# A decoder layer on one core: weight sums one unit ahead, the f split moved to the front, a fused closing LayerNorm, and TensorE's unit loop written out

### Which function is being tuned?

```python
# D_MODEL 2048, FFN_HIDDEN 5632, h has 576 rows that count (512 + 64)
h = layer_norm(ALPHA * x + mixed @ w_out, ln_mix_g, ln_mix_b)
f = (silu(h @ w_ffn_gate) * (h @ w_ffn_up)) @ w_ffn_down
return layer_norm(ALPHA * h + f, ln_ffn_g, ln_ffn_b)

def layer_norm(x, g, b):
    mu = x.mean(-1)
    var = square(x - mu).mean(-1)
    return (x - mu) * rsqrt(var + 1e-5) * g + b
```

### What does the change do?

There are four parts. Sums 0, 1 and 2 of a unit's weights are made during the unit before it (behind its products 5 and 6), sum 3 one product earlier than before; for that DVE's last lap is written out. In the down stage the quarter of f that belongs to a row block is split ahead of the block's own weights and additions, on ACT and on DVE. The closing LayerNorm is two fused instructions on DVE for each tile, (y - mean) * gain and then times 1/deviation plus bias; ACT's pass over the tile and POOL's share of the bias are gone. And TensorE's loop over the laps is a Python loop, so that the 42 units are 42 copies in the program.

```diff
@@ -596,8 +592,7 @@
 
 
             for tt, (t0, n) in enumerate(TT):
-                sp_.wait_ge(y_biased_a, tt + 1)
-                sp_.wait_ge(y_biased_b, tt + 1)
+                sp_.wait_ge(y_done, tt + 1)
                 dst = O["y_s"].rearrange("b t d -> (b t) d") if tt == 4 else O["y_p"][0, t0:t0 + n, :]
                 sp_.dma_start(dst, yo[0:n, tt, :]).then_inc(y_out, 16)
             sp_.wait_ge(y_out, 16 * len(TT))
@@ -1021,7 +1016,7 @@
             for par in range(2):
                 for j in range(PROD):
                     product(par, par, j, ring_slot(par * PROD + j), first=(par == 0))
-            with pe.Fori(0, LAPS) as i:
+            for i in range(LAPS):
                 for n in range(LAP):
                     for par in range(2):
                         for j in range(PROD):
@@ -1439,11 +1434,11 @@
             def downs(b0, f_count, gs, q_free):
 
                 with act.Fori(0, DN) as r:
-                    for q in range(SLOTS):
-                        hi_d(r + (b0 + 1), q)
                     act.wait_ge(f_in[gs], f_count)
                     act.wait_ge(piece_used, q_free)
                     act.copy(fh[gs][:, bass.ds(r, 1), :], f_raw[gs][:, bass.ds(r, 1), :]).then_inc(f_hi, 1)
+                    for q in range(SLOTS):
+                        hi_d(r + (b0 + 1), q)
 
             act.wait_ge(product_done, UNITS * PROD)
             downs(B_FFN, 16, 1, B_FFN * 4)
@@ -1470,11 +1465,6 @@
             for tt, (t0, n) in enumerate(TT):
                 act.wait_ge(y_var, tt + 1)
                 act.activation(small[0:n, 80 + tt:81 + tt], small[0:n, 90 + tt:91 + tt], ACT.Sqrt).then_inc(y_dev, 1)
-            for tt, (t0, n) in enumerate(TT):
-                act.wait_ge(y_scale, tt + 1)
-                act.activation(yo[0:n, tt, :], yo[0:n, tt, :], ACT.Identity, bias=small[0:n, 110 + tt:111 + tt],
-                               scale=small[0:n, 80 + tt:81 + tt]).then_inc(y_normed, 1)
-
 
         @block.vector
         def _(dve):
@@ -1839,8 +1829,13 @@
                 a11, a21, a12, a22 = raw_[:, 0, :, 0:P], raw_[:, 0, :, P:], raw_[:, 1, :, 0:P], raw_[:, 1, :, P:]
                 if n == 0:
                     dve.wait_ge(unit_in[par], sets)
-                elif n in (2, 3):
-                    dve.wait_ge(w_sum, u * 4 + (0, 0, 1, 3)[n])
+                    if not isinstance(u, int) or u > 0:
+                        dve.wait_ge(unit_lo, u * PROD - 2)
+                elif n == 2:
+                    dve.wait_ge(w_sum, u * 4 + 1)
+                elif n == 3:
+                    dve.wait_ge(w_sum, u * 4 + 3)
+                    dve.wait_ge(unit_lo, u * PROD + 3)
                 out, x, y = ((t1[:, :, :], a21, a22), (a21, a11, a21), (t2[:, :, :], t1[:, :, :], a11),
                              (t2[:, :, :], t2[:, :, :], a12))[n]
                 dve.tensor_tensor(out, x, y, ALU.add).then_inc(w_sum, 1)
@@ -1878,17 +1873,17 @@
                 dve.wait_ge(block_done, u * 4 + 4)
                 dve.tensor_tensor(cu[:, :, :], cg[:, :, :], cu[:, :, :], ALU.mult).then_inc(f_ready, 1)
 
-            def unit(u, par, slots, sets, before):
+            def unit(u, par, slots, before, next_sets):
 
                 for j in range(PROD):
-                    if j == 1:
-                        weight_sum(u, par, 0, sets)
-                        weight_sum(u, par, 1)
-                    elif j == 2:
-                        weight_sum(u, par, 2)
-                    elif j == 3:
+                    weight_lo(u, par, j, slots[j])
+                    if j == 2:
                         weight_sum(u, par, 3)
-                    weight_lo(u, par, j, slots[j])
+                    elif j == 5 and next_sets is not None:
+                        weight_sum(u + 1, 1 - par, 0, next_sets)
+                        weight_sum(u + 1, 1 - par, 1)
+                    elif j == 6 and next_sets is not None:
+                        weight_sum(u + 1, 1 - par, 2)
                     before(j)
 
             for r in range(KT):
@@ -1925,7 +1920,10 @@
             weight_lo(0, 0, 4, 0)
             operand_lo(6, b21, 7)
             weight_lo(0, 0, 5, 0)
+            weight_sum(1, 1, 0, 32)
+            weight_sum(1, 1, 1)
             weight_lo(0, 0, 6, 0)
+            weight_sum(1, 1, 2)
 
             def after_gate(u):
                 return lambda j: [block(u, 0, n) for n in ((0, 1), (2,), (3,), (), (), (), ())[j]]
@@ -1938,15 +1936,21 @@
                         f_make(u, m)
                 return at_step
 
-            unit(1, 1, [ring_slot(PROD + j) for j in range(PROD)], 32, after_gate(0))
-            with dve.Fori(0, LAPS) as i:
+            unit(1, 1, [ring_slot(PROD + j) for j in range(PROD)], after_gate(0), 2 * 32)
+
+            def lap(i, last=False):
                 for n in range(LAP):
                     m = i * LAP + (n + 1)
                     for par in range(2):
                         v = 2 * (n + 1) + par
                         u = lap_unit(i, n, par)
-                        unit(u, par, [(v * PROD + j) % RING for j in range(PROD)], m * 32 + 32,
-                             after_gate(u - 1) if par else after_up(u - 1, m - 1))
+                        unit(u, par, [(v * PROD + j) % RING for j in range(PROD)],
+                             after_gate(u - 1) if par else after_up(u - 1, m - 1),
+                             None if last and n == LAP - 1 and par else m * 32 + (32 + 32 * par))
+
+            with dve.Fori(0, LAPS - 1) as i:
+                lap(i)
+            lap(LAPS - 1, last=True)
 
             def lo_d(b, q):
                 lo(b, q, to=wl_d, of=raw_d, high=wh_d)
@@ -1975,21 +1979,21 @@
                 return dve.tensor_tensor(y, y, gl(q % 2), ALU.add)
 
             for r in range(DN):
+                f_rest(1, r, KP + r + 1)
                 dve.wait_ge(h_in[r % 2], 16 * (r // 2 + 1))
                 for q in range(SLOTS):
                     dve.wait_ge(piece_used, (B_FFN + r) * 4 + (q + 1))
                     dve.scalar_tensor_tensor(out=halves(yb[:, r * 4 + q, :]), in0=halves(h_rows[r % 2][:, q, :]), scalar=ALPHA,
                                              in1=gl(q % 2), op0=ALU.mult, op1=ALU.add).then_inc(g_free[q % 2], 1)
                     lo_d(B_FFN + r + 1, q)
-                f_rest(1, r, KP + r + 1)
 
             def downs(b0, gs, f_count):
                 with dve.Fori(0, DN) as r:
                     b = r + b0
+                    f_rest(gs, r, r + (f_count + 1))
                     for q in range(SLOTS):
                         add(b, q, bass.ds(r * 4 + q, 1)).then_inc(g_free[q % 2], 1)
                         lo_d(b + 1, q)
-                    f_rest(gs, r, r + (f_count + 1))
 
             with dve.Fori(0, DOWN_LOOPS) as i:
                 b0 = i * (2 * DN) + (B_FFN + DN)
@@ -2016,18 +2020,15 @@
                 c.link(dve.bn_aggr(small[0:n, 100 + 2 * tt:102 + 2 * tt], ostats[0:n, tt, :]))
                 dve.tensor_scalar(small[0:n, 90 + tt:91 + tt], small[0:n, 101 + 2 * tt:102 + 2 * tt], LN_EPS, None,
                                   ALU.add).then_inc(y_var, 1)
-            for tt, (t0, n) in enumerate(TT):
+                if tt == 0:
+                    dve.wait_ge(gain_in, 32)
+                dve.scalar_tensor_tensor(out=yo[0:n, tt, :], in0=yo[0:n, tt, :], scalar=small[0:n, 100 + 2 * tt:101 + 2 * tt],
+                                         in1=g_row[0:n, :], op0=ALU.subtract, op1=ALU.mult).then_inc(y_gained, 1)
                 dve.wait_ge(y_dev, tt + 1)
                 c.link(dve.reciprocal(small[0:n, 80 + tt:81 + tt], small[0:n, 80 + tt:81 + tt]))
-                dve.scalar_tensor_tensor(out=small[0:n, 110 + tt:111 + tt], in0=small[0:n, 100 + 2 * tt:101 + 2 * tt], scalar=-1.0,
-                                         in1=small[0:n, 80 + tt:81 + tt], op0=ALU.mult, op1=ALU.mult).then_inc(y_scale, 1)
-            dve.wait_ge(gain_in, 32)
-            for tt, (t0, n) in enumerate(TT):
-                dve.wait_ge(y_normed, tt + 1)
-                dve.tensor_tensor(yo[0:n, tt, :], yo[0:n, tt, :], g_row[0:n, :], ALU.mult).then_inc(y_gained, 1)
                 dve.wait_ge(y_gained, tt + 1)
-                dve.tensor_tensor(yo[0:n, tt, POOL_COLS:], yo[0:n, tt, POOL_COLS:], b_row[0:n, POOL_COLS:], ALU.add)\
-                    .then_inc(y_biased_a, 1)
+                dve.scalar_tensor_tensor(out=yo[0:n, tt, :], in0=yo[0:n, tt, :], scalar=small[0:n, 80 + tt:81 + tt],
+                                         in1=b_row[0:n, :], op0=ALU.mult, op1=ALU.add).then_inc(y_done, 1)
 
 
         @block.gpsimd
@@ -2241,10 +2242,6 @@
             pool.wait_ge(piece_used, 4 * B_LAST)
             for row, name in ((g_row, "ln_ffn_g"), (b_row, "ln_ffn_b")):
                 pool.dma_start(row[:, :], I[name].to_broadcast([P, D])).then_inc(gain_in, 16)
-            for tt, (t0, n) in enumerate(TT):
-                pool.wait_ge(y_gained, tt + 1)
```

(8 more changed lines are left out.)

### Where does the old version spend its time?

One profiled execution on the slowest core, in us unless ns is written; L12 is line 12 of the kernel. 1 busy time (PEld: TensorE's weight loads), 2 busy tenths in 40 slices (PEclk: granted clock), 3 DMA queues, 4 the chain that ended last, 5 costly groups with the idle time before them and its releaser, 6 DMA issues.

```text
span 2835.8 us, 48502 instructions
## 1 busy us (share of the span) xinstructions
PE 2592.2 (91%) x18737; PEld 2495.3 (88%) x18737; DVE 1527.0 (54%) x2176; ACT 889.8 (31%) x1445; POOL 343.5 (12%) x330
## 2 busy tenths in 40 slices
PE   6999999999999973999999898989899999999994
PEld 5989898988889963998999898989899999999994
DVE  6334343435665456665656565666666444444446
ACT  4223232224432233333333333333334222222223
POOL 4102121113330560000000000000000000000002
PEclk9999999999999986999999999999999999999997
DMA  5223232331222221233332232332334433333331
GB/s 159 85 83 106 84 104 88 101 99 53 64 58 77 74 94 61 98 106 98 98 107 98 89 108 86 98 107 98 107 98 145 147 95 109 92 98 94 91 106 69
DMA packets 326520, 271.85 MB, mean 96 GB/s; under 512 B 11472, under 2 KB 310944, under 8 KB 324912
## 3 DMA queue, kind: packets, MB, share of 16 engines
q1 hardware_dynamic: 309904, 208.70, 24.1%
q0 software_dynamic: 15760, 55.76, 5.7%
q10 hardware_dynamic: 688, 4.85, 0.5%
HBM read 236.69 MB, written 33.03 MB: 95 GB/s over the span
## 4 chain that ended last, share of the span: by engine, by line
PE 78%; DVE 11%; ACT 5%; issue 4%; POOL 1%; DMA 0%; DVEq 0%; ACTq 0%; POOLq 0%
PE G L634 20%; PE G L622 17%; PE G L1017 15%; PE A L1017 13%; PE G L648 7%; ACT uh L1352 3%; DVE t L1846 2%; PE A L754 1%; DVE unit_raw L1846 1%; ACT lg L1216 1%; DVE cu L1879 1%; PE A L712 1%; DVE yo L2027 1%; PE A L708 1%; PE A L741 1%
## 5 line engine op out<-in xcount | busy, mean ns | idle before, releaser
L1017 PE MATMUL G<-oph,uh 128*128 128x288 f32 x1232 | 379.7, 308 | 125.6 <-DVE ul L1854 64.2
L634 PE MATMUL G<-fh,wh_d 128*128 128x288 f32 x1408 | 421.0, 299 | 26.7 <-DVE fl L1969 26.7
L634 PE MATMUL G<-fl,wh_d 128*128 128x288 f32 x1408 | 419.3, 298 | 0.0
L634 PE MATMUL G<-fh,wl_d 128*128 128x288 f32 x1408 | 416.6, 296 | 0.0
L1486 DVE TENSOR_TENSOR wl<-raw,wh 128x512 fp32r<-128x512 f32 x200 | 164.0, 823 | 419.7 <-ACT wh L1077 419.4
L1017 PE MATMUL G<-opl,uh 128*128 128x288 f32 x1232 | 372.8, 303 | 0.0
L1017 PE MATMUL G<-oph,ul 128*128 128x288 f32 x1232 | 371.4, 301 | 0.0
L1017 PE MATMUL A<-oph,uh 128*128 128x288 f32 x1232 | 366.7, 298 | 0.0
L1017 PE MATMUL A<-opl,uh 128*128 128x288 f32 x1232 | 363.5, 295 | 0.0
L1017 PE MATMUL A<-oph,ul 128*128 128x288 f32 x1232 | 362.2, 294 | 0.0
L1017 PEld LDWEIGHTS G<-oph,uh 128*128 128x128 f32 x1232 | 240.5, 195 | 134.8 <-DVE ul L1854 70.5
(11 more groups left out here) (275 smaller groups left out, 4806.3 us busy)
## 6 DMA issues: line engine op xcount, KB each, us to landing
unit_raw<-in_w_ffn_gate SPq DMA_DIRECT2D x44, 1024.0 KB, 6.4
unit_raw<-in_w_ffn_up SPq DMA_DIRECT2D x44, 1024.0 KB, 6.4
raw_d<-in_w_ffn_down SPq DMA_DIRECT2D x176, 256.0 KB, 2.7
raw<-in_w_in SPq DMA_DIRECT2D x168, 256.0 KB, 2.9
raw<-in_w_out SPq DMA_DIRECT2D x64, 256.0 KB, 2.7
f_dram<-cu POOLq DMA_DIRECT2D x22, 576.0 KB, 4.1
f_raw<-f_dram POOLq DMA_DIRECT2D x11, 1152.0 KB, 6.6
states<-in_state_ret POOLq DMA_DIRECT2D x32, 256.0 KB, 4.7
```

Source lines behind the costliest of these rows:

```text
L634: mm = pe.matmul(G[:, q % 2, n, 0:NL], w[:, q, k, :], x[gs][:, k, n * NL:(n + 1) * NL], start=one, stop=(k == KP - 1 and w is wl_d))
L1017: mm = pe.matmul(out, w[slot][:, k, :], x[:, k, :], start=(one and k == 0 and n == 0), stop=(k == HK - 1 and n == 2), skip_group_check=True)
```

### What were the times without the change?

| what | us |
|---|---|
| time, median of 3 runs | 2845.28 |
| the profiled execution, its time | 2837.38 |
| the profiled execution, its span | 2835.8 |
| PE busy over the span | 2592.2 (91%) |
| DVE busy over the span | 1527.0 (54%) |
| ACT busy over the span | 889.8 (31%) |
| unit stage from 1147 to 2190: PE / DVE / ACT busy | 985.7 / 653.2 / 376.9 |
| DMA engines, mean busy share from 1147 to 2190 | 0.31 |
| inside the second lap of the loop, 1309.0 to 1315.8: PE busy | 0.13 of 6.80 |
| down stage from 2190 to 2736: PE busy | 519.3 of 546.0 |
| closing LayerNorm: first aggregate of its statistics starts | 2796.87 |
| its multiplication by the gain, 128x2048, before and beside POOL's addition | 2.29 and 5.1 |
| last store is issued | 2831.19 |
| one weight sum, 128x1024 | 1.22 |

### What did the forecast say?

TensorE was taken to bound the stages the change touches, so its standing or slow time counts. Gains of 74 (unit stage), 27 (down stage) and 7.5 (closing LayerNorm) sum to about 108 us: 2737 us, range 2721 to 2763.

### Faster or slower?

New time over old: 0.9566, so faster.

The changed kernel takes 2721.7 us (median of 4 runs, 2720.7 to 2724.6) against 2845.6 for the kernel before (4 runs on the same chip). The ratio is 0.9566, with a 95% interval of 0.9549 to 0.9582: 124 us less.

What follows compares the result with a forecast made beforehand.

Steps and rivals of the forecast that it cites:

- The unit stage: Units 1 to 43 on TensorE: 1043.0 us where 963.8 are needed; a gain of 74 us was forecast.
- 75 of 79 us of excess: Unit stage: 79 us over 43 units of 22.41; 75 to be gained, less 1 for a sum.
- the turn of the loop: Unit stage: the pair across the loop's end takes 54.0 us, TensorE standing with old inputs; six turns vanish in straight code.
- VectorE's late queue: Unit stage: pairs take 46.5 us, 1.7 over 44.8, as the next copy comes late; moving three sums gives 3.4 slack.
- The 1 us for a sum on the front's path: Front of the unit stage: 1 us taken off the 75 gained, for a sum landing on that path.
- The down stage: Ten groups take 542.7 us against 506.9; the f split at the front removes the waits, gaining 27 of 36.
- 0.9 us a group for loop code: Down stage: about 0.9 us a group kept back for loop code hidden by the waits, so 27 of 36 gained.
- The closing LayerNorm: End of kernel: POOL and DVE slow each other; ten fused passes of 2.3 us end the kernel at 2828.3, gaining 7.5.
- The way to the other side: Unit stage: straight code must be fetched, TensorE pauses 6.8 us once per unit, about 2980 us; chance of slower 0.03.

### Why was the prediction right, and where it was off?

The prediction said 2737 us, a gain of 108, in a range from 2721 to 2763. The kernel before takes 2845.6 us and the changed one 2721.7. The direction and the mechanisms were right; one term was too small. The time lies 0.7 us inside the lower edge of the range, and that it is not outside is luck.

**The main cause.** TensorE bounded both stages, and the change took away three kinds of standstill on it. Put in alone (the kernel before took 2844.8 us beside these), TensorE's unit loop written out gained 46.5 us (2798.3), the f split at the front of each row block 45.5 (2799.4), and the fused closing LayerNorm 7.9 (2837.0). All but the straight code gave 2767.4; less the two other parts measured alone, the early weight sums are worth about 24 us, a difference and not a run of its own. Its trace bears that out: 1019.9 us for units 1 to 43 against 1043.0. In the trace of the changed kernel TensorE works through these units and ten groups of the down stage without waiting: 971.0 and 506.7 us, against 1043.0 and 542.7.

**The unit stage: right in mechanism and size.** The forecast took 75 of 79 us of excess over units of 22.41 us; the trace shows 72.0: 39.4 of stops at the six turns, 18.0 of pauses in the other pairs and 14.7 of matmuls at the lower clock. The 7 us that stay are in units of 22.58 us. Of the two sources named, the turn of the loop was TensorE's own affair: with only that loop written out the pair across a turn fell from 54.0 to 46.6 us, while the other engines went on turning there; with all the rest of the change and the loop put back the stop was still 6.6 us. The loss per turn is the stop of 6.0 to 7.0 us and the slow matmuls behind it, where the clock is granted at 0.50 (1.2 GHz) for 3.0 to 5.4 us and a unit takes 24 to 25 us for 22.5. The other source, VectorE's late queue, cost 1.2 us of pause in each pair; with the sums made one unit ahead it is gone, loop or no loop. The 1 us for a sum on the front's path was right too: the front of the stage is 0.7 us longer in three of four profiled executions with the new order; in the fourth, that of the changed kernel, it is 3.4 us longer, with more matmuls at the lower clock.

**The down stage: right in mechanism, too small.** This is the term that was off. Ten groups took 542.7 us where ten of 50.69 would take 506.9, so the waits for the last quarter of f cost 36 us. The forecast kept 0.9 us a group for loop code that these waits were thought to hide, and took 27. Measured alone, the part gained 45.5, which is 18.5 more. First, there was nothing to hide: with the waits gone ten groups ran in 506.7 us without a gap, their loops included, so the 9 us kept back were gained as well. Second, the wait's full price was read from one execution. Behind gaps of the same length the clock fell in some cases and not in others: ten groups took 542.7 us in the profiled execution of before, and 550.0 and 552.9 in two other kernels with the same down stage, with the same sum of gaps (26.4 to 26.5 us in all three) and more slow matmuls. That also is most of the difference between the 116.8 us that the two spans show and the 124 that the timed runs show: the profiled execution of before was, at 2837.4 us, one of the fast ones.

**The closing LayerNorm: right.** Forecast 7.5, measured 7.9 alone and 8.7 in the trace. VectorE's multiplication took 5.1 us because it stood until GpSimd's addition ended; alone it took 2.29, and the fused passes take 2.35.

**The way to the other side did not come about.** The forecast's strongest case against itself was that straight code has to be fetched and that TensorE then pauses once per unit as at a turn, near 2980 us. No unit paused: each takes 22.58 us, against 22.52 inside a loop. The argument against it was that within a lap, which is straight code, no such stop appeared, and it held.

**What stays open.** Why a turn stops TensorE for 6.0 to 7.0 us in the unit stage and 1.5 to 1.7 in the down stage, when there the body of the loop was made 8 row blocks (768 matmuls) long. A body of 12 units instead of 6 left the price of a turn as it was (7.8 and 7.6 us timed, though its stop is in two parts, 5.55 us together), and short loops of 96 matmuls turned for nothing. More packets of code are fetched around a turn (4 against 1 in the same 20 us). The rows fit a fetch of the loop's head: in the unit loop of 6 matmuls come back 2.9 us after the second of two packets that begin inside the stop; in the down stage 2.9 us after one packet that began 1.4 us before the matmuls ended. What sets the number of packets and their start no run shows. The Trainium skill, "Runtime: NRT & Kernel Launch", section "Instruction fetch mechanics", says that a taken branch to code outside the prefetched window must fetch it first; the free turns of the short loops, the costly ones of the long bodies and the straight code without a stop agree with that, the two prices it does not explain. Also open is why a unit takes 22.58 us in straight code, 22.52 in the loop, and the last one 22.40.

### What carries over to other kernels?

Where the bounding engine stands at the turn of a long loop with its inputs old, write out that engine's loop alone; the other engines may keep theirs if they have slack. When producers run in the queue of a second engine, order that queue by who waits: what is needed only in the next round goes where this engine has room, and what ends the next group's wait goes first. The price of a short gap before TensorE is the gap and what the clock does behind it, so read it from several executions before putting a number on it.

### What was not expected?

- Gaps of the same length (2.3 to 2.8 us) had two prices. The clock stayed at 1.00 behind four of ten gaps in one execution (50.95 us for 384 matmuls) and fell to 0.50 behind all of them in another (52.3 to 53.7 us).
- TensorE turned short loops for nothing that the trace shows: 3984 matmuls in 525.67 us, 0.132 us each, across nine short loops and an outer one.
- The price of a turn did not grow with the body from 6 to 12 units (7.6 and 7.8 us a turn in the timed runs), and was far smaller in the down stage, with stops of 1.5 to 1.7 us and 7.3 us for three turns.
- VectorE did not run slowly beside GpSimd, it stood: 5.10 us for a pass was 2.95 us until GpSimd's addition ended and 2.15 us of its own work.
